# A blockwise matrix inversion with its identity folded into the masks and twelve sub-steps per round, and unread identity products in four phases

## What was changed

An inversion holds U (the inverse so far) and T (its transpose), and a level makes X = (masked A)T and then U' = U + XU-like and T' = T + UX-like products. Before, GpSimd masks A for each level, VectorE adds the product to T, and an identity product adds U on TensorE. After, A has the identity taken off once on the diagonal (GpSimd, `unit`), all levels multiply by the same A, and VectorE masks X on its way out of PSUM with masks that hold the identity (`turn_masks` works them out at the start of the phase). The sums with U, T and I thus come out of the products themselves. The row differences of the decay move to GpSimd, the copy of T and of the last U to ScalarE, and the state is cleared by GpSimd. The sixth level makes U by a product like the others, and a transpose of T for it goes. A round has 12 sub-steps, an inversion 18. Apart from that, `keep_running` issues identity products of 512 columns whose result nobody reads: 20 at the start of the RG-LRU, 20 and 10 at the start of the delta rule, 10 at the start of the merge, 24 ahead of the ConvFFN.

```diff
+def keep_running(e, sh, bank, n):
+    for _ in range(n):
+        e.matmul(bank[:], sh.ident_r[:, 0], sh.ident_r[:, 0].unsqueeze(1).broadcast_to([P, 4, P]), start=True, stop=True)
...
-SUBSTEPS = 13
+SUBSTEPS = 12
-DEPTH = 19
-LEAD = (19, 26)
+DEPTH = 18
+LEAD = (18, 24)
-K_A, K_FIRST, K_TURN, K_LEVEL, K_ATT, K_NEXT, K_NEXT_EXP, K_LOW, K_R, K_U = 0, 2, 4, 5, 7, 11, 12, 15, 17, 18
+K_A, K_FIRST, K_TURN, K_LEVEL, K_LOW, K_ATT, K_DIFF, K_NEXT, K_NEXT_EXP, K_R, K_U = 0, 2, 3, 4, 6, 7, 10, 11, 12, 16, 17
...
+        def turn_masks(e, lo, hi, done):
+            n = hi - lo
+            e.tensor_tensor(level_mask[:, lo:hi, 1:], base[:, 1:].unsqueeze(1).broadcast_to([P, n, LEVELS - 1, P]), level_mask[:, lo:hi, 1:],
+                            ALU.subtract).then_inc(done, 1)
+            e.tensor_tensor(level_mask[:, lo:hi, 0], level_mask[:, lo:hi, 0], sh.ident.unsqueeze(1).broadcast_to([P, n, P]),
+                            ALU.subtract).then_inc(done, 1)
...
         @block.gpsimd
-            def level(rnd, half, l):          # seven times an inversion
-                e.tensor_tensor(by_two(am[place_of(rnd, half)][:, l % 2], n), by_two(at[place_of(rnd, half)], n), spread(level_mask[:, s:s + n // 2, l, :]),
-                                ALU.mult).then_inc(am_ok[half], 1)
+            def unit(rnd, half):              # once an inversion
+                e.tensor_tensor(at[place_of(rnd, half)][:, 0:n], at[place_of(rnd, half)][:, 0:n], sh.ident.unsqueeze(1).broadcast_to([P, n, P]),
+                                ALU.subtract).then_inc(unit_ok[half], 1)
+            def differences(rnd, half):
+                    y = e.tensor_tensor(dec[place_of(rnd, half)][:, x:x + 2], rbt[place_of(rnd, half)][:, x:x + 2], of.broadcast_to([P, 2, P]), ALU.subtract)
...
         @block.tensor
             def first_transpose(rnd, half):
+                if (rnd, half) == (0, 1):
+                    keep_running(e, sh, ps_u[2], 10)
...
             def level_x(rnd, half, l):
-                e.wait_ge(am_ok[half], 7 * rnd + l + 1)
+                if l == 1:
+                    e.wait_ge(ah_ok[half], rnd + 1)
-                    mm = e.matmul(..., am[place_of(rnd, half)][:, l % 2, x], tt[...], start=True, stop=True)
+                    mm = e.matmul(..., ah[place_of(rnd, half)][:, x], tt[...], start=True, stop=True)
             def level_t(rnd, half, l):
-                if l < LEVELS - 1:
-                    add_identity_product(ps_u[place_of(rnd, half)], 0, ut[place_of(rnd, half)], n)
-                    for x in range(n):
-                        mm = e.matmul(q(ps_u[place_of(rnd, half)], x), xs[place_of(rnd, half)][:, x], ut[place_of(rnd, half)][:, x], start=False, stop=(x == n - 1))
+                for x in range(n):
+                    mm = e.matmul(q(ps_u[place_of(rnd, half)], x), xs[place_of(rnd, half)][:, x], ut[place_of(rnd, half)][:, x], start=True, stop=True)
             def newton_r(rnd, half):
-                for x in range(n):
-                    tr = e.matmul(of4(ps_u[...])[:, x:wide(x, n)], tt[...][:, x], sh.ident_r[:, 0:wide(x, n) - x], start=True, stop=True)
-                e.matmul(ps_x[place_of(rnd, half)][:, 0:n * P], sh.ident_r[:, 0], ..., start=True, stop=False)
-                add_identity_product(ps_x[place_of(rnd, half)], 1, tt[place_of(rnd, half)], n, first=False)
             def newton_u(rnd, half):
-                add_identity_product(ps_x[place_of(rnd, half)], 0, ut[place_of(rnd, half)], n)
...
+            keep_running(e, sh, ps_u[2], 20)
             for rnd in range(-2, ROUNDS):
                 window(rnd)
...
         @block.vector
             def exponents(rnd, half):         # four operations of 128x128 before, one of 128x512 after
+                e.tensor_tensor(by_two(dec[...], n), by_two(dec[...], n), spread(off[:, mask:mask + n // 2]), ALU.min).then_inc(dd_ok[half], 1)
-            def add_t(rnd, half, l):
-                e.tensor_tensor(tt[...][:, 0:n], tt[...][:, 0:n].bitcast(F32), of4(ps_x[...])[:, 0:n], ALU.add).then_inc(tt_ok[half], 1)
+            def mask_x(rnd, half, l):
+                e.tensor_tensor(by_two(xs[...], n), by_two(of4(ps_x[...]), n), spread(level_mask[:, s:s + n // 2, l, :]), ALU.mult).then_inc(xs_ok[half], 1)
+            def add_twice(rnd, half):
+                e.tensor_tensor(xs[...][:, 0:n], of4(ps_x[...])[:, 0:n], twice[:].unsqueeze(1).broadcast_to([P, n, P]), ALU.add).then_inc(xs_ok[half], 1)
...
+            e.wait_ge(first_masks, 16)
+            e.tensor_tensor(base[:], level_mask[:, 0], level_mask[:, 1], ALU.add).then_inc(base_ok, 1)
+            e.wait_ge(base_ok, 1)
+            e.tensor_tensor(base[:], base[:], sh.ident.unsqueeze(1).broadcast_to([P, LEVELS, P]), ALU.subtract).then_inc(base_ok, 1)
+            e.wait_ge(base_ok, 2)
+            turn_masks(e, 0, 2, turned)
...
         @block.scalar
-            def copy_x(rnd, half, l):
+            def copy_t_level(rnd, half, l):
+                e.activation(tt[...][:, 0:n], of4(ps_x[...])[:, 0:n], ACT.Copy).then_inc(tt_ok[half], 1)
+            def keep_u(rnd, half):
+                e.activation(uf[:, rnd % 2, half, 0:n], of4(ps_x[...])[:, 0:n], ACT.Copy).then_inc(uf_ok[half], 1)
...
         # rg_lru, ahead of its first product:      keep_running(e, sh, ps_d[0], 20)
         # merge_and_ffn, ahead of its first job:   keep_running(e, sh, ps_d[0], 10)
         # merge_and_ffn, after square_sums(1, k):  keep_running(e, sh, ps_d[0], 24)
```

More of the change, by code:

```diff
@@ L1341, in deltanet @@
         ah, al, tt, ut, xs = (set_tile(n, F32R) for n in ("ah", "al", "tt", "ut", "xs"))
-        am = [sb(f"d_am{s}", [P, 2, 4, P], F32R) for s in range(SETS)]
+        base = sb("d_base", [P, LEVELS, P], BF16)
         uf = sb("d_uf", [P, 2, 2, 4, P])
@@ L1373, in deltanet @@
         rb_in = [sem(f"d_rb_in{s}") for s in range(SETS)]
-        dd_ok, dec_ok, kk_ps, at_ok, am_ok, u1_ok, t1_ps = (
-            halves(x) for x in ("dd_ok", "dec_ok", "kk_ps", "at_ok", "am_ok", "u1_ok", "t1_ps"))
+        diff_ok, dd_ok, dec_ok, kk_ps, at_ok, unit_ok, u1_ok, t1_ps = (
+            halves(x) for x in ("diff_ok", "dd_ok", "dec_ok", "kk_ps", "at_ok", "unit_ok", "u1_ok", "t1_ps"))
         tt_ok, x_ps, xs_ok, t_ps, u_ps, ut_ok, uf_ps, uf_ok = (
@@ L1378, in deltanet @@
         ats_ok, ah_ok, al_ok = (halves(x) for x in ("ats_ok", "ah_ok", "al_ok"))
-        kq_ps, att_ok = sem("d_kq_ps"), sem("d_att_ok")
+        kq_ps, att_ok, base_ok, turned, turned_rest = (sem(f"d_{x}") for x in ("kq_ps", "att_ok", "base_ok", "turned", "turned_rest"))
         st_ok, new_st, keep_ok, sw_ok, end_ok, ks_ps, r_ok, y_ps, vn_ok, kd_ok, su_ps = (
@@ L1439, in _ @@
         def _(e):
-            by_two = lambda x, n: x[:, 0:n].rearrange("p (d i) n -> p d i n", i=2)
-            spread = lambda m: m.unsqueeze(2).broadcast_to([P, m.shape[1], 2, P])
-            def level(rnd, half, l):
+            def unit(rnd, half):
                 n = len(lanes(rnd, half))
[L1445 to L1456, removed]
-                    e.wait_ge(ats_ok[half], pair(rnd) + 1)
-                e.tensor_tensor(by_two(am[place_of(rnd, half)][:, l % 2], n), by_two(at[place_of(rnd, half)], n), spread(level_mask[:, s:s + n // 2, l, :]),
-                                ALU.mult).then_inc(am_ok[half], 1)
+                if (rnd, half) == (1, 1):
+                    e.wait_ge(masks_in, 32)
+                    e.wait_ge(base_ok, 2)
+                    turn_masks(e, 2, 7, turned_rest)
+                e.wait_ge(at_ok[half], rnd + 1)
+                if own(rnd):
+                    strict_a(rnd, half)
+                    e.wait_ge(ats_ok[half], pair(rnd) + 1)
+                e.tensor_tensor(at[place_of(rnd, half)][:, 0:n], at[place_of(rnd, half)][:, 0:n], sh.ident.unsqueeze(1).broadcast_to([P, n, P]),
+                                ALU.subtract).then_inc(unit_ok[half], 1)
@@ new lines, in differences @@
+            def differences(rnd, half):
+                e.wait_ge(rb_in[place_of(rnd, half)], rows_loaded(rnd, half))
+                wait_earlier(e, at_ok, rnd, half, 1, 1)
+                r, h = earlier(rnd, half)
+                if r >= 0 and own(r):
+                    e.wait_ge(att_ok, 2 * pair(r) + (1 - h) + 1)
+                got = lanes(rnd, half)
+                for x in range(0, len(got), 2):
+                    hd, d, c = got[x]
+                    g = column(rnd, hd, d)
+                    of = sh.gcol[:, c:c + 2, g:g + 1] if got[x + 1][2] != c else sh.gcol[:, c, g:g + 2].unsqueeze(2)
+                    y = e.tensor_tensor(dec[place_of(rnd, half)][:, x:x + 2], rbt[place_of(rnd, half)][:, x:x + 2], of.broadcast_to([P, 2, P]), ALU.subtract)
+                y.then_inc(diff_ok[half], 1)
@@ L1481, in invert @@
                 if k == K_A:
[L1482 to L1489, removed]
+                    unit(rnd, half)
                 if k == K_LOW:
                     low_a(rnd, half)
+                if k == K_DIFF and rnd + 1 < ROUNDS:
```

(82 more changed lines are left out.)

35 lines of the change are left out of this document (11 added, 24 removed).

## The computation

```python
u = modulate(rmsnorm(h, g_pre_mix), ...)
q, k, v, z, a, b, xl, yl, mg = split(u @ w_in)
y_dn = gated_deltanet(q, k, v, z, a, b, ...)     # both directions, 8 heads of 128
y_lru = rg_lru(xl, yl, ...)
...                                              # merge, ConvFFN
# in gated_deltanet, for every chunk of tokens:
decay = exp(where(incl, g[..., :, None] - g[..., None, :], -inf))
lower = where(strict, einsum('...ik,...jk->...ij', k_beta, k) * decay, 0.0)
t_inv = triangular_solve(eye + lower, eye, left_side=True, lower=True, unit_diagonal=True)
# then over the chunks in order: v_new = u - w @ state; out = ...; state = ...
```

## Baseline

| what | value |
|---|---|
| time, median of 3 runs | 1724.19 us (1721.86 to 1735.19) |
| time of the profiled execution | 1721.02 us |
| its span on the slowest core | 1719.2 us |
| TensorE matmul busy in the span | 1457.5 us (85%) |
| VectorE busy | 1143.7 us (67%) |
| ScalarE busy | 901.5 us (52%) |
| GpSimd busy | 352.7 us (21%) |
| mean granted TensorE clock, by core | 0.939 to 0.945 |

### One profiled run, no edit

How to read it: one execution, slowest core, us unless ns; L and a number is a source line. 1 busy time by engine, 2 the same in 40 slices (tenths; PEclk the granted TensorE clock), 3 DMA queues, 4 the chain that set the end, 5 groups by cost and what they waited for, 6 DMA issues and landing times. The chain is left out here.

```text
span 1719.2 us, 26231 instructions; the slowest of 8 cores (1703.5 to 1719.2 us)
## 1 busy us (share of the span) xinstructions
PE 1457.5 (85%) x9996; PEld 1326.3 (77%) x9996; DVE 1143.7 (67%) x2025; ACT 901.5 (52%) x1498; POOL 352.7 (21%) x383
## 2 busy tenths in 40 slices
PE   2569999999599999814988988988988859699997
PEld 1269999999598888604888888888888759588885
DVE  2727777777448898854687667758776546676664
ACT  4415555554459889843555555555555444732222
POOL 0000000000000000004576555656655400000000
PEclk9789999999799999957999989999998979899999
DMA  8234445443332223015300030022020076167873
GB/s 253 101 113 131 166 153 154 156 166 125 119 96 77 68 84 95 16 28 169 123 14 16 14 117 17 13 68 69 10 50 2 1 220 205 53 206 249 246 250 116
DMA packets 70763, 186.00 MB, mean 108 GB/s; under 512 B 12576, under 2 KB 35760, under 8 KB 67440
## 3 DMA queue, kind: packets, MB, share of 16 engines
q1 hardware_dynamic: 59744, 158.00, 29.7%
q10 hardware_dynamic: 10896, 26.33, 4.2%
HBM read 162.72 MB, written 21.58 MB: 107 GB/s over the span
## 5 line engine op out<-in xcount | busy, mean ns | idle before, releaser
L1458 POOL TENSOR_TENSOR d_am<-d_at,d_level 128x512 fp32r<-128x512 f32 (+1 forms) x224 | 253.7, 1149 | 553.5 <-DVE d_at L1701 450.5
L456 PE MATMUL p_ps_d<-u_hi,p_w_hi 128*128 128x396 f32 (+3 forms) x672 | 208.8, 311 | 32.7 <-DVE p_w_lo L323 32.7
L456 PE MATMUL p_ps_d<-u_hi,p_w_lo 128*128 128x396 f32 (+3 forms) x672 | 207.0, 308 | 0.0
L456 PE MATMUL p_ps_d<-u_lo,p_w_hi 128*128 128x396 f32 (+3 forms) x672 | 206.3, 307 | 0.0
L1892 ACT ACTIVATE d_ut<-d_ps_u 128x512 fp32r<-128x512 f32 (+1 forms) x192 | 109.3, 571 | 151.3 <-PE d_ps_u L1571 118.7
L1716 DVE TENSOR_TENSOR d_tt<-d_tt,d_ps_x 128x512 fp32r<-128x512 f32 (+1 forms) x192 | 121.1, 648 | 95.5 <-PE d_ps_x L1566 95.4
L1887 ACT ACTIVATE d_xs<-d_ps_x 128x512 fp32r<-128x512 f32 x224 | 121.8, 571 | 96.0 <-PE d_ps_x L1554 60.5
L999 PE MATMUL l_ps_d<-u_hi,l_w_hi 128*128 128x256 f32 (+3 forms) x448 | 141.5, 316 | 13.1 <-DVE l_w_lo L323 13.1
L456 PEld LDWEIGHTS p_ps_d<-u_hi,p_w_hi 128*128 128x128 f32 x672 | 126.9, 189 | 33.1 <-DVE p_w_lo L323 32.8
L999 PE MATMUL l_ps_d<-u_hi,l_w_lo 128*128 128x256 f32 (+3 forms) x448 | 135.7, 303 | 0.0
L999 PE MATMUL l_ps_d<-u_lo,l_w_hi 128*128 128x256 f32 (+3 forms) x448 | 135.1, 302 | 0.0
(11 more groups left out here) (315 smaller groups left out, 3663.2 us busy)
## 6 DMA issues: line engine op xcount, KB each, us to landing
m_raw<-in_w_up SPq DMA_DIRECT2D x43, 512.0 KB, 5.7
p_raw<-in_w_in SPq DMA_DIRECT2D x32, 512.0 KB, 3.9
p_ada_w<-in_w_ada SPq DMA_DIRECT2D x16, 1024.0 KB, 5.7
l_raw<-in_w_in SPq DMA_DIRECT2D x32, 512.0 KB, 3.9
merge_raw<-in_w_up SPq DMA_DIRECT2D x21, 512.0 KB, 5.7
m_raw<-in_w_down SPq DMA_DIRECT2D x20, 512.0 KB, 4.6
a_ada_w<-in_w_ada SPq DMA_DIRECT2D x8, 1024.0 KB, 16.7
d_rbt<-decay_scratch SPq DMA_DIRECT2D x60, 128.0 KB, 4.1
```

Source lines behind the costliest of these rows:

```text
L456: mm = e.matmul(ps_d[no % 3][:, 0:width], wt[:, slot, k, :], u[:, k, c0:c0 + width], start=(i == 0), stop=(i == 3 * KT - 1))
L1458: e.tensor_tensor(by_two(am[place_of(rnd, half)][:, l % 2], n), by_two(at[place_of(rnd, half)], n), spread(level_mask[:, s:s + n // 2, l, :]),
```

## Measured

New time over old: 0.945, so faster.

The kernel after takes 0.945 of the time before (95% interval 0.937 to 0.953): 1631 us against 1726 us on average, 95 us less. The median of all its four timed executions is 1655.6 us, since in two of them the cores of one die ran at a lower clock, and the ratios here leave such executions out. The profiled execution took 1633.6 us. The forecast was 1668 us with a range of 1638 to 1702 us, a gain of 56 us: the direction was right, and the gain 1.7 times as large.

A forecast was written before the change was run, and what follows sets the result against it. The prediction took TensorE to pace the steady delta rule. Its terms, -56 (work), -8 (waits for T), +12 (bunching), +4 (masks) and -8 (unread products), summed to -56 us, giving 1668 us, likely between 1638 and 1702 us.

The forecast's parts named there:

- TensorE sets the pace: Steady delta rule: TensorE is busy 89 to 90 us of 100, so work leaving it counts nearly in full.
- The removed work: Delta rule inversions: 4,480 columns net leave TensorE, 2.6 us per inversion, about 75 us, of which 56 us counted.
- 146 ns per 256 columns: TensorE price in the inversions, from records of 465 ns for 512 columns and 319 ns for 256.
- three quarters of 75 us: Inversions: about 29 full ones save 75 us; because records overlap, only 56 us is taken.
- The waits for T at the Newton step: TensorE's waits in the inversions, 27 us in all, were to shrink by perhaps 8 us.
- All three inversions in flight now stand at the same kind of sub-step: Delta rule: copies bunch on ScalarE and masks on VectorE, giving back 12 us.
- Turning the masks: Delta rule start: this precedes the first U, for which TensorE already waits 18 us; plus 4 us.
- The unread products return 8 us in all: Phase starts: unread products fill waits and return 2 to 4 us each where the clock is low, 8 in all.
- The way to the other side: Delta rule: bunching grows a sub-step from about 2.7 to over 3.0 us, about 1735 us; slower by over 1%: 0.06.

The follow-up runs named there:

- the aligned kernel: Kernel after with 14 sub-steps and leads 18 and 26, all inversions at the same kind of sub-step; ratio 0.952 to the kernel before, stretch 511.0 us.
- the mixed one: Kernel after with 14 sub-steps and leads 18 and 25, halves at different kinds of sub-steps; ratio 0.969 to the kernel before, stretch 542.6 us.

## Afterwards

### Why the prediction was wrong in size

The kernel went from 1726 to 1631 us, 95 us less, where 56 us were forecast. The main cause of the measured outcome: matmul work that TensorE no longer does, eight identity products and four transposes an inversion. The delta rule lost 94 of its 594 us (median core, first transpose to last product). With only this work put back, as unread products, the kernel took 1681 us, and the stretch went from 500.1 to 552.1 us, 52 us more; between cores with nearly the same time at half clock it was 64 us. Another 31 us came from the 12 aligned sub-steps, which took away waits for masks: with 13 sub-steps alone the stretch was 531.2 us. The last 11 us are the rest of the change together, the distance from the kernel before (594.3 us) to the one with the work put back and 13 sub-steps (582.8 us): 21 us less idle time, less the 10 us that the sixth level's U products cost. Nothing of the gain is measured to come from the unread products.

Point by point:

- TensorE sets the pace, so what leaves it counts nearly in full: right in the main. Products put back filled some 5 us of idle time and lengthened the stretch by 52 us.
- The removed work, forecast at 56 us net of the U products that it gains (146 ns per 256 columns, three quarters of 75 us): near, and not for the reason given. Removed work less U products is worth some 42 us in the medians (52 - 10), and 46 to 54 us between cores with like time at half clock (56 us with 13 sub-steps and 64 us with 12, less 10). The 146 ns are a difference of two records' lengths, in which a fixed part that overlaps cancels, so the discount of a quarter had no ground in them; starts in the timeline give the same price, 0.29 us for a 512-column identity product (904.65 to 904.94 us, core 5 of the kernel before). At that price, with 0.50 us for a set of four transposes, the removed work would be some 85 us before the U products, and put back it cost 64 at most. Also, four of the 32 inversions are of half size, not six (120 first transposes in the trace), which adds 2 us to the 75.
- The waits for T at the Newton step, 27 us in all, shrink by perhaps 8: the term was mis-sized. They vanished wholly. It is not because the transposes behind the wait are gone: with them put back, the wait ahead of them was 0.2 us with 13 sub-steps and none with 12 (core 5). What is left is the rest of the change, the copy of T by ScalarE, the U product that now covers it, and the shorter inversion; no run takes them apart.
- All three inversions in flight now stand at the same kind of sub-step, so copies bunch, which costs 12 us: this is the step that failed, and in its sign. Together with the 8 us above it made +4 us of waits; the measured change in idle time of TensorE is -39 us (76.7 to 37.8). Some 24 us of it are the 12 aligned sub-steps (61.5 us idle with 13). Alignment was a gain: with 14 sub-steps the aligned kernel's stretch is 32 us shorter than that of the mixed one, 10 to 12 us of it at like time at half clock, and the wait for the masks is 3 us in the one and 27 us in the other. The copies do bunch, but ScalarE is busy only 62 to 66 us of 100 in the steady part, and what counts, as far as the timelines tell, is how much of other inversions' work lies between a product and the one that reads it.
- The number of sub-steps was given no price in the sum, though it is in the first lines of the diff. 13 sub-steps in the kernel after cost 31 us in the medians, with the removed work put back and without it.
- The clock was given no price either. In the steady part it was 0.97 to 0.98 before and mostly 0.93 after; the stretch has 72 us at half clock in place of 48, which took back some 11 us.
- Turning the masks costs 4 us at the start of the delta rule: it agrees. Without the unread products the median core needs 22.8 us to its first transpose, against 18.7 us before the change.
- The unread products return 8 us in all: wrong. They return those 4 us at the start of the delta rule and some at the merge (98.4 to 105.0 us to the first ConvFFN product on the four cores with the higher clock, 100.7 to 107.6 us before), but the kernel without them takes 0.942 of the time before and the kernel with them 0.945, with intervals that overlap.
- The way to the other side, sub-steps that grow from 2.7 us to over 3.0 us: they shrank. In the steady part of core 5 the output product that ends four rounds comes every 144 us before and every 119.5 us after, which is 2.8 us and 2.5 us a sub-step.

The sum that the medians give: 52 for the work, 31 for the sub-steps, 11 for the rest, 0 for the unread products, 94 us. TensorE's busy time in the stretch fell by 55 us (517.4 to 462.1), near the 56 us of the forecast's work term; the forecast missed the 39 us of idle time.

### What to carry to other kernels

In a software pipeline on in-order engines, the period and the offsets of the copies in flight are quantities with a price of their own: count for each hand-over (product, mask, product) how much of the other copies' work the fixed order puts between its two ends, before and after the change. Engines that look more bunched may wait less. Test the period and the work apart from each other, by putting each back alone, and compare cores with like time at half clock: here the medians said 52 us for the work and like clocks said 56 to 64. And products that only hold the clock up should be timed by themselves, since what they return at the start of a phase need not reach the end.

### What the runs showed of the hardware

A 128-column product with a weight load of its own costs nearly as much as one of 256 columns: at full clock 0.11 us from start to start (core 5 of the kernel with 13 sub-steps), against 0.12 us (the first products of the merge, core 5 of the kernel after, at 1289.07 and 1289.19 us).

```profile
1071.05 0.27 PE L1606 MATMUL d_ps_x<-d_tt,d_ah 128*128 128x128 f32 x1
...
1071.16 0.28 PE L1607 MATMUL d_ps_x<-d_tt,d_al 128*128 128x128 f32 x1
```

The Trainium skill, "TensorE: Matmul & The Clock Gate", section "LDWEIGHTS (loading the stationary operand)", puts a load at its columns divided by 1.2, in ns, which makes an estimate of 107 ns for 128. The 110 ns here agree with it at full clock, if it is the load that sets the distance. At half clock the distance is another, and the measurement decides: the same pair of instructions in the kernel after, core 5, stands 0.21 to 0.22 us apart.

```profile
969.44 0.41 PE L1606 MATMUL d_ps_x<-d_tt,d_ah 128*128 128x128 f32 x1
969.66 0.41 PE L1607 MATMUL d_ps_x<-d_tt,d_al 128*128 128x128 f32 x1
969.87 0.41 PE L1606 MATMUL d_ps_x<-d_tt,d_ah 128*128 128x128 f32 x1
```

The clock fell in short waits between dense stretches. In the kernel after, core 5, the granted clock is 1.00 up to 964.6 us and then 0.50 for 13.7 us, and so again at 1084.0 and 1203.5 us. Each fall came at the same place in the order: TensorE had waited 1.56 us for the copy of T, worked for 1.2 us, and stood in a wait of 1.36 us for the outputs of the pair of heads. It was then busy 12.8 us of 13 during the low stretch. The DMA traffic is not what these have in common, 0.74 of the engines' time in the first and 0.01 in the third.

```profile
950.00:964.00 14.00, 12.22 (x105) 11.78 (x103) 8.77 (x25) 10.72 (x23) 0.65 (x1) 1.00 0.01 1
965.00:978.00 13.00, 12.78 (x60) 12.78 (x61) 5.79 (x11) 5.67 (x12) 4.33 (x7) 0.50 0.74 275
...
1204.00:1217.00 13.00, 12.84 (x60) 12.85 (x61) 5.78 (x11) 5.61 (x12) 4.26 (x7) 0.50 0.01 1
```

TensorE did 60 products in those 13 us and 105 in the 14 us before. Such falls fit the 25 us of busy time by which the two kernels of 14 sub-steps differ with the same products: the mixed one has 48 us more at half clock.

A third value, 0.81, appeared in the kernel after. In the delta rule it is on two cores, 2 and 3. Core 2, while it was at that clock and then in the next 77 us; and core 0, of the same die, in the same two stretches:

```profile
802.00:892.00 90.00, 87.53 (x642) 86.13 (x641) 57.63 (x122) 56.04 (x117) 35.05 (x45) 0.81 0.27 70
892.00:969.00 77.00, 73.69 (x630) 72.36 (x628) 53.99 (x130) 52.06 (x113) 25.85 (x37) 1.00 0.06 14
```
```profile
802.00:892.00 90.00, 85.33 (x694) 83.38 (x694) 61.42 (x129) 58.82 (x128) 43.20 (x50) 0.96 0.31 69
892.00:969.00 77.00, 72.59 (x612) 71.27 (x612) 55.31 (x130) 50.22 (x109) 26.56 (x38) 0.98 0.13 15
```

The same page of the Trainium skill, section "Seeing it yourself", tells of a peak-current limit that takes a whole die to 13/16 of its clock once a third core runs dense matmuls, and holds it while the load lasts. The value agrees (0.81). For the rest, the delta rule of this trace differs: core 0 of the same die is at 0.96 in that stretch, and core 2 goes back to 1.00 while it is busy 74 us of 77. The ConvFFN of the same trace comes nearer to it: there all four cores of this die are at 0.81 for some 150 us, and those of the other die are not. Core 3, and core 4 of the other die:

```profile
1310.00:1385.00 75.00, 72.14 (x516) 70.24 (x516) 40.92 (x64) 35.46 (x53) 0.00 (x0) 0.81 0.59 200
```
```profile
1310.00:1385.00 75.00, 68.23 (x532) 66.28 (x530) 41.85 (x64) 36.04 (x55) 0.00 (x0) 0.98 0.61 211
```

In the kernel without unread products two cores alone, 4 and 5, are at 0.81 in the ConvFFN, and the other two of their die are not.
